# Eighteen weight units of the second layer copied to bf16 ahead of use, in a two-layer hybrid decoder step on eight cores

### What is the reference?

```python
D_MODEL = 1024; SEQ = 2048; DEPTH = 2; G = 256; CONF_WIDTH = 31; D_FF = 2816
for l in range(DEPTH):
    h = rmsnorm(x, norm_mix_pre[l])
    (a_b, a_c, a_u, b_p, c_q, c_f, c_i, c_g, d_a, d_g) = jnp.split(h @ w_in[l], 10, axis=-1)
    ya = a_b * causal_dwconv(a_c * a_u, s_conv[:, l], conv_w[l])            # width 3
    yb = grouped_matmul(multiscale_pool(b_p, ...), pool_w[l]) * pool_scale[l]
    yc, st = hgrn2(c_q, c_f, c_i, c_g, lower[l], s_hgrn[:, l], hgrn_norm[l]) # chunked scan
    u = d_a * jax.nn.sigmoid(d_g)
    yd = silu(layernorm(causal_dwconv(u, s_conf[:, l], conf_dw[l]) + conf_b[l]))  # width 31
    mix = jnp.concatenate([ya, yb, yc, yd], axis=-1) @ w_out[l]
    x = x + rmsnorm(mix, norm_mix_post[l])
    h = rmsnorm(x, norm_ffn_pre[l])
    ff = (jax.nn.silu(h @ w_gate[l]) * (h @ w_up[l])) @ w_down[l]
    x = x + rmsnorm(ff, norm_ffn_post[l])
```

### What was edited?

- After every fourth unit loaded from unit 244 on (slot 3, the program's fourth), GpSimd also issues a copy from DRAM to DRAM, float32 to bf16, of one of 18 units of layer 1: gate and up 0 to 8. The first tile of layer 1 then loads these from the bf16 copy and neither casts nor stores them.
- The other gate and up units of layer 1 are stored in its first tile if their number is 9 to 15 and in its second tile from 16 on. Before, all but numbers 8 and 17 were stored in the first tile. Layer 0 keeps the old rule.
- At the start the weight loads wait for 2 pieces of x and not for 4.
- The second channel half of the width-31 convolution on TensorE (`cv`, 1) runs two chunk steps later.
- `PLACES` is new. The largest difference is slot 1 on TensorE: before, mixer steps stood among all gate and up units and the first down steps, up to place 47; now they stand by place 33, as in slot 2, and 5 more at place 44.

```diff
+AHEAD = 9
@@ mixer_steps
-    st += [("cv", g, 0), ("cv", g, 1), ("ca", g, 0), ("zb", g, 0), ("ca", g, 1), ("zb", g, 1), ("cb", g, 0), ("ca", g, 2), ("cb", g, 1),
+    st += [("cv", g, 0), ("ca", g, 0), ("zb", g, 0), ("ca", g, 1), ("cv", g, 1), ("cb", g, 0), ("zb", g, 1), ("ca", g, 2), ("cb", g, 1),
@@ PLACES["PE"], slots 1, 2 and 5
-        "90002222022210025211702100401122121312032031211a000000500000",
-        "0d0000000000000000050000a00500002360a04223214230208a00000050",
-        "d000000000000000050000a00500002360a04223214023208a0000005000",
+        "90000a0050002360a0432221031203208a00000000005000000000000000",
+        "0d0000000000000000050000a005000290a0432221031230208a00000050",
+        "d000000000000000050000a005000290a0432221031203208a0000005000",
@@ wants_store
+    if kind in ("gate", "up") and g >= NTILE:
+        return i >= AHEAD and t == (0 if i < 16 else 1)
@@ gpsimd
+            begin = 28 + 2 * 96 + 24
+            ahead = dict(zip(range(begin, begin + 72, 4), [(NTILE, kind, j) for j in range(AHEAD) for kind in ("gate", "up")]))
+            def copy_ahead(name):
+                n = len(stored)
+                src, copy, w = source(name)
+                pool.wait_ge(wb_out[n % NWB], ("wb", n - NWB))
+                pool.dma(copy, src).then_inc(wb_out[n % NWB], ("wb", n))
+                stored[(name[0] // NTILE,) + name[1:]] = n
-            for k in range(4):
+            for k in range(2):
                 pool.wait_ge(x_in[0][k], ("x", 0))
+                if unit_key in stored:
+                    pool.wait_ge(wb_out[stored[unit_key] % NWB], ("wb", stored[unit_key]))
                 pool.dma(WR[:, slot, 0:w], copy if unit_key in stored else src).then_inc(w_in_slot[slot], name)
+                if i in ahead:
+                    copy_ahead(ahead[i])
```

More of the change, by code:

```diff
@@ L188 @@
         "",
-        "90002222022210025211702100401122121312032031211a000000500000",
-        "0d0000000000000000050000a00500002360a04223214230208a00000050",
-        "d000000000000000050000a00500002360a04223214023208a0000005000",
[L192 to L195, removed]
+        "90000a0050002360a0432221031203208a00000000005000000000000000",
+        "0d0000000000000000050000a005000290a0432221031230208a00000050",
+        "d000000000000000050000a005000290a0432221031203208a0000005000",
+        "0d0000000000000000050000a006000290a0432221031230208a00000050",
+        "d000000000000000050000a005000290a0432221031203208a0000005000",
+        "0d0000000000000000050000a005000290a0432221031230208a00000050",
+        "d000000000000000050000a005000290a0432221031203208a0000005000",
         "090000000000000000000000000000000000000000000000000000000000",
@@ L200 @@
         "",
[L201 to L207, removed]
+        "900000e010002090a0405040203020508020202010200600000000000000",
+        "009000000000101010105000e0001000b0a0405040200802000a03030205",
+        "9000000000101010105000e0001000b0a0405040203007000a0303020500",
+        "009000000000101010105000f0001000b0a0405040200802000a03030205",
+        "9000000000101010105000e0001000b0a0405040203007000a0303020500",
+        "009000000000101010105000e0001000b0a0405040200802000a03030205",
+        "9000000000101010105000e0001000b0a0405040203007000a0303020500",
         "009000000000000000000000000000000000000000000000000000000000",
@@ L212 @@
         "",
[L213 to L220, removed]
+        "06020803030601070c0404030202050b0002020102030000000000000000",
+        "01020201020600000000020209030106080c040403020000000000000000",
+        "030102020600000000020209030106080c04040302020000000000000000",
+        "01020201020600000000020209030107080c040403020000000000000000",
+        "030102020600000000020209030106080c04040302020000000000000000",
+        "01020201020600000000020209030106080c040403020000000000000000",
+        "030102020600000000020209030106080c04040302020000000000000000",
+        "010202010201000000000000000000000000000000000000000000000000",
         "",
```

### What did one profiled run look like?

The page is one execution under the profiler, slowest core; times in us unless marked ns, Lnnn a source line. Parts: engine busy times, 40 slices in busy tenths (PEclk is TensorE's granted clock), DMA queues, the critical chain, the costliest instruction groups (busy, mean ns, idle before and its releaser), DMA issues.

```text
span 1733.3 us, 37928 instructions; the slowest of 8 cores (1723.0 to 1733.3 us)
## 1 busy us (share of the span) xinstructions
PE 1613.4 (93%) x14064; PEld 1300.8 (75%) x14064; DVE 839.3 (48%) x1790; ACT 756.5 (44%) x1180; POOL 518.5 (30%) x966
## 2 busy tenths in 40 slices
PE   5666999999999999999999889999999999999995
PEld 3434877888778887888878668688887888778884
DVE  5546535346444555354563545534555355535312
ACT  2455345432655335543455325463355543554111
POOL 2411443223234221223413333222332422222220
PEclk9957999999999999999999999999999999999998
DMA  9934998886769856459948999767666975535542
GB/s 211 250 73 105 203 212 196 119 223 184 166 146 215 243 144 161 116 168 230 232 116 187 220 224 223 141 118 206 197 168 140 217 245 140 154 112 149 180 128 99
DMA packets 128563, 301.69 MB, mean 174 GB/s; under 512 B 23424, under 2 KB 36864, under 8 KB 128384
## 3 DMA queue, kind: packets, MB, share of 16 engines
q0 software_dynamic: 92192, 246.67, 61.2%
q1 hardware_dynamic: 36192, 52.60, 9.8%
HBM read 282.48 MB, written 70.97 MB: 204 GB/s over the span
## 4 chain that ended last, share of the span: by engine, by line
PE 79%; DMA 6%; ACT 4%; SPq 4%; DVE 4%; issue 2%; POOL 0%; DVEq 0%; ACTq 0%; POOLq 0%
PE pf L94 50%; PE pm L94 28%; SPq L130 4%; ACT L100 2%; DMA XB<-x 2%; DMA WR<-w_in_u 2%; DVE FFR L103 1%; DMA UDX<-FFR 1%; DVE NTMP L111 1%; ACT TMPF L100 1%; ACT RSTM L100 1%; DMA WR<-w_down_u 1%; DMA XB<-xT 1%; ACT FFR L100 0%; DMA wb<-WR 0%
## 5 line engine op out<-in xcount | busy, mean ns | idle before, releaser
L94 PE MATMUL pf<-HF,WR 128*128 128x272 bf16 x5632 | 686.3, 282 | 19.0 <-ACT TMPF L100 7.5
L94 PEld LDWEIGHTS pf<-HF,WR 128*128 128x128 bf16 x5632 | 550.5, 99 | 136.0 <-issue 30.5
L130 POOL DMA_DIRECT2D WR<-wb x520 | 279.0, 538 | 746.0 <-PE pf L94 451.7
L94 PE MATMUL pf<-ACTB,WR 128*128 128x272 bf16 x2816 | 335.5, 280 | 0.8 <-DMA WR<-w_down_u 0.8
L94 PEld LDWEIGHTS pf<-ACTB,WR 128*128 128x128 bf16 x2816 | 275.1, 98 | 53.5 <-issue 2.3
L94 PE MATMUL pm<-H,WR 128*128 128x272 bf16 x2240 | 272.6, 280 | 17.7 <-DMA WR<-w_in_u 13.0
L103 DVE TENSOR_TENSOR ACTB<-pf,TMPF 128x544 bf16<-128x544 f32 x176 | 127.2, 723 | 319.6 <-PE pf L94 206.7
L94 PEld LDWEIGHTS pm<-H,WR 128*128 128x128 bf16 x2240 | 218.3, 98 | 64.2 <-issue 23.7
L100 ACT ACTIVATE TMPF<-pf 128x544 f32<-128x544 f32 x176 | 109.9, 624 | 304.0 <-PE pf L94 276.4
L100 ACT ACT_TABLE_LOAD x123 | 157.8, 1283 | 84.0 <-PE pm L94 50.8
L100 ACT ACTIVATE MR<-pm 128x544 f32<-128x544 f32 (+4 forms) x184 | 95.0, 526 | 187.4 <-PE pm L94 187.2
(11 more groups left out here) (122 smaller groups left out, 1311.0 us busy)
## 6 DMA issues: line engine op xcount, KB each, us to landing
WR<-wb POOLq DMA_DIRECT2D x488, 256.0 KB, 3.8
wb<-WR POOLq DMA_DIRECT2D x176, 256.0 KB, 7.7
WR<-w_down_u POOLq DMA_DIRECT2D x64, 256.0 KB, 6.0
WR<-w_gate_u POOLq DMA_DIRECT2D x48, 256.0 KB, 7.8
WR<-w_up_u POOLq DMA_DIRECT2D x48, 256.0 KB, 7.8
WR<-w_in_u POOLq DMA_DIRECT2D x40, 256.0 KB, 10.3
XB<-xT SPq DMA_DIRECT2D x32, 272.0 KB, 9.7
x<-FFR SPq DMA_DIRECT2D x32, 272.0 KB, 12.9
```

The source lines that it names most:

```text
L94: return Ins(self.h and self.h.matmul(out, lhsT=lhsT, rhs=rhs, start=start, stop=stop))
L130: return Ins(self.h and self.h.dma_start(out=out, in_=in_))
```

### How fast was the old version?

| | before |
|---|---|
| median of 3 runs | 1731.25 us (1729.68 to 1845.5) |
| profiled execution, its own time | 1734.8 us |
| its span, slowest core (core 7) | 1733.3 us |
| spans of the cores | 1723.0 to 1733.3 us |
| granted TensorE clock, all cores | 0.969 to 0.973 |
| TensorE busy | 1613.4 us (93%) |
| VectorE, ScalarE, GpSimd busy | 839.3, 756.5, 518.5 us |
| read from DRAM, written | 282.48 MB, 70.97 MB |

### What happened to the run time?

New time over old: 0.985, so faster.

The kernel after takes 1704.19 us (1703.31, 1704.19, 1707.94), against 1730.5 us before (1729.42 to 1732.61). The ratio is 0.985, with a 95% interval of 0.9833 to 0.9867: 1.5% faster, or 26 us.

What follows compares the result with a forecast made beforehand. The prediction took TensorE's own work to bound the kernel nearly everywhere, except slot 5, where the DMA engines are full. Its terms: 1731 - 18 - 1 + 1 + 2 = 1715 us, range 1704 to 1729.

Steps and rivals of the forecast that it cites:

- The main cause: Slot 5: full DMA engines (share 1.05) delay float32 gate and up loads; bf16 loads without stores return most of 23 us.
- Its size, 18 us: Slot 5: 18 us come back of the 23 us by which it is longer than slot 3.
- the 5 us that were to stay: Slot 5: the rest of the 23 us stays because units 9 to 15 still load float32 and store.
- The way of the wait: Slot 5: the waits that end last are float32 loads of up and gate units, 7.0 and 4.4 us.
- The copies were free: Slot 3, DMA share 0.57: the 18 copies placed there should cost nothing or nearly.
- the term for the later convolution and the start, "about 1 more": Later second convolution half and earlier first loads: about 1 us gained.
- The loss in slot 1: Slot 1, DMA share 0.91: last gate, up and down units almost without mixer work need faster loads; 2 us lost.
- the strongest way to the other side: Slot 1: DMA a third behind in its last 60 us loses 20 us; with copies delaying slot 3's loads, near 1737.
- The loss in slot 6: Slot 6, DMA share 0.73: 12 float32 gate and up units and their stores instead of 4; 1 us lost.

### Why the prediction came out as it did

The forecast was 1715 us, a gain of 16 us. Measured were 1704.19 us, a gain of 26 us, at the lower edge of the stated range.

**The main cause was right.** The prediction said that slot 5, the first feed-forward of layer 1, was held up by full DMA engines, and that reading 18 weight units as bf16 with no stores would give back most of it. (A slot is one of the program's stages: one pair's feed-forward with the next pair's mixers.) With the copies and the new store rule alone the kernel took 1715.64 us (ratio 0.9909) against 1731.1 us, and slots 4 and 5 together went from 422.3 to 403.0 us. That is the main cause of the 26 us, with 15.8 of them: full DMA engines (share 1.02 from 980 to 1022 us, TensorE busy 27.73 of 42) no longer hold TensorE up (41.41 of 42 after, share 0.94). The prediction named loads and stores together; taken apart, the missing stores are worth 12.0 us and the bf16 loads 7.3. Moving the stores to the next tile without copying gained nothing (1738.7 us): in this kernel the next slot then stalls in the same way.

**Its size, 18 us, is near in part by luck.** The term was 18 of the 23 us by which slot 5 is longer than slot 3. The 23 us are those of core 7, the slowest of the profiled execution; the median core had 19. And the 5 us that were to stay, since units 9 to 15 still load float32 and store, did not stay: after the change slot 5 takes 203.4 us, as slot 3 does. The copies gave 19.3 us by the slots of one execution each, and 15.8 by the ratio of the whole.

**The way of the wait was half right.** The prediction saw the weight loads as what TensorE waits for. With the copies made but slot 5's loads left float32 the kernel took 1724.8 us, and TensorE waited for no weight unit in slot 5. It waited 5.2 to 8.3 us for ScalarE, which itself waited 11.3 to 13.3 us for x to land.

**The copies were free, as said.** In slot 3 they raised the DMA share from 0.57 to 0.68, and with the copies alone the slot took 205.4 us, as before.

**The step that failed is the term for the later convolution and the start, "about 1 more".** It was mis-sized: the new orders with the earlier start, without copies, took 1720.9 us (ratio 0.9939), 10.6 us less than before. The prediction took the stretches in which TensorE is busy for 98% as having nothing left. But a busy matmul is not one at full clock. In the kernel before, slot 6 has two waits of 0.4 us among the small matmuls of the chunk steps, and then this (timeline of TensorE, core 7):

```profile
1320.44 0.27 PE L97 MATMUL pm<-IDOB,MR 128*128 128x128 bf16 x2 [0.39 <-DVE FFR L111]
...
1322.71 0.27 PE L97 MATMUL pm<-IDOB,MR 128*32 128x128 bf16 x2 [0.44 <-ACT MR L100]
...
1323.10 4.39 PE L94 MATMUL pf<-ACTB,WR 128*128 128x272 bf16 x22
```

The granted clock of those us (stretches of 4 us, core 7 before; the clock is the number ahead of the DMA share):

```profile
1321.00:1325.00 4.00, 3.49 (x30) 2.32 (x31) 3.15 (x11) 2.89 (x5) 0.69 (x2) 0.79 0.90 200
1325.00:1329.00 4.00, 4.00 (x31) 2.71 (x30) 3.10 (x9) 1.04 (x3) 0.00 (x0) 0.78 0.04 12
```

A mean of 0.79 is a mixture of the two levels, 2.4 and 1.2 GHz. The same matmuls in the kernel after, where no wait stands among the chunk steps:

```profile
1293.25 0.29 PE L98 MATMUL pm<-IDOB,MR 128*32 128x128 bf16 x2
...
1293.61 2.72 PE L95 MATMUL pf<-ACTB,WR 128*128 128x272 bf16 x22
```

The same 22 matmuls take 2.72 us and not 4.39. So the lower clock costs 1.67 us, in time that counts as busy. It is the whole gain of the slot, as the other cores of the same execution show. All eight have the same two waits in slot 6. On six the clock fell, and the slot took 197.6 to 197.7 us. On cores 5 and 6 it did not, and the slot took 196.1 us, as long as it takes after the change without the waits (196.0 to 196.3 us on seven cores). Core 5 before:

```profile
1317.14 0.27 PE L97 MATMUL pm<-IDOB,MR 128*32 128x128 bf16 x2 [0.44 <-ACT MR L100]
...
1317.52 2.72 PE L94 MATMUL pf<-ACTB,WR 128*128 128x272 bf16 x22
```

So the waits themselves cost next to nothing, and the fall does not follow them every time. In slots 2, 3, 6 and 7 the two waits stand on all cores of the kernel before, and the clock fell in 22 of these 32 cases. With the new orders alone it fell in none of 32; in the kernel after it fell in one, behind core 5's wait of 2.87 us. The Trainium skill says in "TensorE: Matmul & The Clock Gate", section "Part 1: The HAM clock gate", that the lower level is the default and that activity lifts it. This trace agrees in so far as the mean clock of 0.79 follows the waits and the small matmuls.

A further 4.3 us of the orders' gain lie in slots 4 and 5. With the new orders alone no core waits for the convolution's spread input (`UDX`) there; in the kernel before all eight do, for 0.8 to 3.1 us, core 7 the longest:

```profile
PE pm L94 <- DMA UDX<-FFR: 3.0, 1, 3.0
```

The falls of the clock behind the two waits are gone there too. How the 4.3 us divide between the two is not shown.

When only the convolution was put back into the kernel after, it took 1721.01 us: waits of 1.70 us for `UDX` and of 1.05 us for a PSUM bank appeared in slot 3.

**The loss in slot 1 did not come.** The prediction took off 2 us for slot 1, whose new order leaves the last ten gate and up units and the down units bare, and gave this as the strongest way to the other side. With the new orders alone, and in the kernel after, TensorE waits for no weight unit in slot 1 on any core.

**The loss in slot 6 came, and was hidden.** The prediction took off 1 us there, for 12 units loaded as float32 and stored where there had been 4. With the copies alone TensorE waits 0.7 to 1.8 us for `UDX` in slot 6 on every core. It does so too on every core of the two other kernels that load and store such units there (the stores moved alone, the copies made but not used in slot 5), and on no core of the kernel before or of the one with the new orders alone. The slot's length hid it (197.5 us with the copies alone, 197.7 before), since the clock did not fall in that slot of that execution. In the kernel after one core of eight waits so, for 2.87 us. That core's slot 6 takes 200.5 us and not 196.1, and it ends the kernel 5.7 us after the next.

Together: the copies with slot 6's loss were forecast as 18 - 1 = 17 us and measured as 15.8 by ratio. The orders and the start with slot 1's loss were forecast as 1 - 2, a loss of 1 us, and measured as a gain of 10.6. So the orders were given 11.6 us too little and the copies 1.2 too much, which makes the 10 us between the 16 forecast and the 26 measured.

### What carries over to other kernels?

When one stage stalls on full DMA engines and an earlier one has room, do the conversion of its data early and keep the written copy; moving only the stores to the next stage moved the stall with them here. Count all the bytes that meet in the stalled stretch, with x's and the stores', at the rate that the trace shows there.

Don't take the operand named by the longest wait for the only one that is late. Here x landed late on the same full engines, and held TensorE up by way of ScalarE once the weights came in time.

Don't take a stretch with 98% busy for one with nothing left: compare the time of the same group of matmuls, on several cores and in several slots. Behind two waits of 0.4 us a lower clock cost 1.67 us here, in 22 cases of 32.

An order of steps and the numbers that place them belong together: price them together, and expect new waits when one is changed alone.

### What did the runs show of the hardware?

- Two waits of 0.39 and 0.44 us among matmuls of 64 and 128 columns were followed by a lower clock in 22 of 32 cases of one execution: on core 7 a mean of 0.79 over 4 us, and 22 matmuls in 4.39 us and not 2.72. In the other 10 cases, with the same instructions and waits, the clock stayed full. I had not expected a fall behind waits this short.
- Copies from DRAM to DRAM with a cast, 256 KB written each, landed in 5.0 to 5.9 us (median) beside a slot's other traffic, and bf16 weight loads then landed in 4.1 to 4.3 us where they had 3.3 to 3.4. All 18 copies of slot 3 stand on GpSimd's queue in the trace. The Trainium skill says in "DMA: Bandwidth & Descriptors", section "SWDGE vs HWDGE vs iDMA", that a DMA that casts must be issued from GpSimd.
- With DMA engines full, a store's time to landing went to 16.6 us and a float32 load's to 18.9 us, at the same 235 GB/s at which they took 5.6 and 6.0 us after the change.
